# Decoder step: the second list's down matrix is loaded before its next gate matrix, the sample tile gets buffers of its own, and the second row gather waits for the first

## The diff under test

There are three edits.

1. `smp_qk`, `smp_v` and `smp_glu` are new names for `mid[:, 7168:7680]`, which nothing else uses between the projection and the load of `w_out`. The sample tile's q and k, v, and gated rows are written there and no longer in slot 0 of the rings. The waits of ACT and DVE for slot 0 to be free go, and `evac_page(0)` waits only for the prompt's stores. The load of `w_out` on SP, which overwrites the new rooms, waits for `conv_st` in their stead.
2. On SP the down matrices of step 0 are issued before the wait for `g_mm` and ahead of the gate of step 1, behind a new wait for `wu_in[1]`, the landing of the second list's up matrix.
3. On POOL a wait for `xg_in[0]`, the landing of the first gather, stands between `fetch_x(0)` and `fetch_x(1)`.

```diff
+        smp_qk = mid[:, 7168:7168 + 2 * P]
+        smp_v = mid[:, 7168 + 2 * P:7168 + 3 * P]
+        smp_glu = mid[:, 7168 + 3 * P:7168 + 4 * P]
...
                 if t == NTP - 1:
-                    sp.dma_start(new_conv_prompt[0, 0], glu_t[P - TAIL:P, s, :]).then_inc(S["conv_st"], 16)
+                    sp.dma_start(new_conv_prompt[0, 0], glu_t[P - TAIL:P, s, :]).then_inc(kv_st[s], 16)
...
+            sp.wait_ge(S["conv_st"], 16 * 5)
             sp.wait_ge(S["s_mm"], DB)
...
+            sp.wait_ge(wu_in[1], 16)
+            load_w(wd_sb, w_down, wd_in, e0, (0, None))
             sp.wait_ge(S["g_mm"], 1)
             settle(sp)
             sp.sem_inc(wg_in[0], 16)
             sp.dma_start(wg_sb[:, 1, :, :], w_gate[0, bass.ds(e1[1], 1), :, :].rearrange("a (k p) n -> p (a k) n", p=P),
                          cond=e1[1] != e0[1]).then_inc(wg_in[1], 16)
-            load_w(wd_sb, w_down, wd_in, e0, (0, None))
...
             fetch_x(0)
+            pool.wait_ge(xg_in[0], 16)
             fetch_x(1)
...
-            act.wait_ge(kv_st[s], 32 * (NTP // 2))
-            nc.scalar.activation(v_t[:, s, 0:P], bank[:, 0, 2 * P:3 * P], ACT.Copy).then_inc(S["v_done"], 1)
+            nc.scalar.activation(smp_v, bank[:, 0, 2 * P:3 * P], ACT.Copy).then_inc(S["v_done"], 1)
...
                 if n == 0:
-                    act.wait_ge(kv_st[0], 32 * 5)
-                    act.wait_ge(kv_st[1], 32 * 4)
-                    act.wait_ge(S["conv_st"], 16 * 6)
+                    act.wait_ge(kv_st[0], 32 * (NTP // 2))
+                    act.wait_ge(kv_st[1], 32 * (NTP // 2) + 16)
...
-            dve.wait_ge(kv_st[s], 32 * (NTP // 2))
-            V.tensor_tensor(qk_t[:, s, 0:2 * P].rearrange("p (h d) -> p h d", d=HD),
+            V.tensor_tensor(smp_qk.rearrange("p (h d) -> p h d", d=HD),
```

More of the change, by code:

```diff
@@ L551, in store_sample @@
                 sp.wait_ge(S["qk_done"], NT)
-                sp.dma_start(ks_out.rearrange("b (j n) -> j b n", j=4), qk_t[:, s, P:2 * P]).then_inc(kv_st[s], 16)
+                sp.dma_start(ks_out.rearrange("b (j n) -> j b n", j=4), smp_qk[:, P:2 * P]).then_inc(kv_st[s], 16)
                 sp.wait_ge(S["v_done"], NT)
-                sp.dma_start(vs_out.rearrange("b (j n) -> j b n", j=4), v_t[:, s, 0:P]).then_inc(kv_st[s], 16)
+                sp.dma_start(vs_out.rearrange("b (j n) -> j b n", j=4), smp_v).then_inc(kv_st[s], 16)
                 for j in range(4):
@@ L557, in store_sample @@
                                          [[TAIL * CC, DB], [CC, DS], [1, P]]),
-                                 glu_t[NS * j:NS * (j + 1), s, 0:P]).then_inc(S["conv_st"], 16)
+                                 smp_glu[NS * j:NS * (j + 1), :]).then_inc(S["conv_st"], 16)
             def store_mods(w):
@@ L801, in _ @@
                     pool.wait_ge(S["const_in"], 16 * N_CONST)
-                normed = qk_t[:, t % 2, 0:2 * heads * HD].rearrange("p (w h d) -> p w h d", w=2, d=HD)
+                normed = (qk_t[:, t % 2, :] if t < NTP else smp_qk).rearrange("p (w h d) -> p w h d", w=2, d=HD)
                 pool.tensor_tensor(normed, normed, qkw[:, :, :].unsqueeze(2).broadcast_to([P, 2, heads, HD]), ALU.mult)\
@@ L1156, in _ @@
                         act.wait_ge(S["qkT_st"], 32 * NTP)
-                        act.wait_ge(kv_st[1], 32 * (NTP // 2))
+                        act.wait_ge(kv_st[1], 32 * (NTP // 2) + 16)
                     else:
@@ L1363, in turn_post @@
                 for ch in range(NCH if t < NTP else 1):
-                    mm = pe.transpose(bank[:, 7, ch * P:(ch + 1) * P], glu_t[:, s, ch * P:(ch + 1) * P], identf[:, :])
+                    gated = glu_t[:, s, ch * P:(ch + 1) * P] if t < NTP else smp_glu
+                    mm = pe.transpose(bank[:, 7, ch * P:(ch + 1) * P], gated, identf[:, :])
                 mm.then_inc(S["post_ps"], 1)
@@ L1381, in turn_sample_qk @@
                 for j in range(2):
-                    pe.transpose(bank[:, 5 + j, 0:P], qk_t[:, NTP % 2, j * P:(j + 1) * P], identf[:, :])\
+                    pe.transpose(bank[:, 5 + j, 0:P], smp_qk[:, j * P:(j + 1) * P], identf[:, :])\
                         .then_inc(S["post_ps"], 1)
@@ L2009, in _ @@
             dve.wait_ge(S["post_ps"], 3 * (NTP - 2) + 1)
-            V.tensor_tensor(glu_t[:, s, 0:P], bank[:, 3, 0:P], sg_t[:, s, 0:P], ALU.mult)\
+            V.tensor_tensor(smp_glu, bank[:, 3, 0:P], sg_t[:, s, 0:P], ALU.mult)\
                 .then_inc(S["glu_done"], 1)
```

## The program it belongs to

```python
u = jnp.einsum('bnd,de->bne', h, w_in_l)                       # -> q, k, v, ca, cg, 512 columns each
q, k = rmsnorm(heads(q), qn), rmsnorm(heads(k), kn); glu = ca * jax.nn.sigmoid(cg)
att = stick_breaking(q, k, v, q_pos, k_pos, bias)               # the sample also over 1024 cached keys
cv  = conv_module(glu_ext, conv_w, conv_b, conv_ln_g, conv_ln_b) # causal, 31 taps, layer norm, swish
x   = x + gate1 * mix_merge(att, cv, w_out)
# mixture of experts: 16 experts in 4 groups, the two best of the best group per token
a = jnp.einsum('nd,edf->nef', t, wg)                            # gate  1024 x 512 per expert
b = jnp.einsum('nd,edf->nef', t, wu)                            # up    1024 x 512
act = jax.nn.silu(a) * b * gates[:, :, None]
x = x + gate2 * jnp.einsum('nef,efd->nd', act, wd)              # down  512 x 1024
```

## Baseline

| | |
|---|---|
| median of 3 | 1249.69 us |
| the profiled execution's own time | 1246.21 us |
| its span | 1244.5 us |
| PE busy | 1150.9 us (92%) |
| DVE busy | 602.6 us (48%) |
| ACT busy | 337.2 us (27%) |
| POOL busy | 252.1 us (20%) |
| DMA moved | 253.37 MB, mean 204 GB/s |

### Its profile

One profiled execution on the slowest core, in us unless ns is written; L12 is line 12 of the kernel. 1 busy time (PEld: TensorE's weight loads), 2 busy tenths in 40 slices (PEclk: granted clock), 3 DMA queues, 4 the chain that ended last, 5 costly groups with the idle time before them and its releaser, 6 DMA issues.

```text
span 1244.5 us, 19620 instructions
## 1 busy us (share of the span) xinstructions
PE 1150.9 (92%) x6769; PEld 539.9 (43%) x6769; DVE 602.6 (48%) x1161; ACT 337.2 (27%) x713; POOL 252.1 (20%) x312
## 2 busy tenths in 40 slices
PE   6999999999978798998999974899999999999996
PEld 3444444444435566665544443233333333333332
DVE  0010867787689988887965357021221221221212
ACT  2132222122037788887312221000000000000000
POOL 2011101111059500000010001123223233232322
PEclk8999999999988999999999995899999999999999
DMA  9933333322246475654843245997688876977653
GB/s 358 335 134 102 103 102 106 105 81 84 87 150 214 135 225 162 219 159 152 318 144 118 85 150 185 356 398 280 229 283 335 300 286 241 360 252 251 218 215 128
DMA packets 115859, 253.37 MB, mean 204 GB/s; under 512 B 15054, under 2 KB 29518, under 8 KB 114760
## 3 DMA queue, kind: packets, MB, share of 16 engines
q1 hardware_dynamic: 94241, 208.42, 48.1%
q0 software_dynamic: 17568, 39.35, 9.1%
q10 hardware_dynamic: 3984, 4.72, 1.1%
HBM read 399.77 MB, written 39.22 MB: 353 GB/s over the span
## 4 chain that ended last, share of the span: by engine, by line
PE 79%; DVE 6%; DMA 6%; issue 4%; ACT 3%; SPq 0%; POOL 0%; ACTq 0%; DVEq 0%; POOLq 0%
PE bank L1780 20%; PE bank L1457 20%; PE bank L1794 10%; PE bank L1648 8%; PE bank L1437 3%; DMA big<-in_w_gate_dram 2%; PE bank L1491 2%; PE bank L1531 2%; PE bank L1770 1%; PE bank L1313 1%; PE bank L1541 1%; PE bank L1519 1%; DMA big<-in_w_down_dram 1%; DVE big L2060 1%; DMA mid<-in_w_ada_dram 1%
## 5 line engine op out<-in xcount | busy, mean ns | idle before, releaser
L1780 PE MATMUL bank<-big,mid 128*64 128x512 f32 x1232 | 282.2, 598 | 2.0 <-DMA big<-in_w_gate_dram 1.9
L1457 PE MATMUL bank<-big 128*128 128x512 f32 x560 | 249.2, 598 | 0.1
L1457 PEld LDWEIGHTS bank<-big 128*128 128x128 f32 x560 | 103.6, 190 | 131.3 <-issue 131.3
L1953 DVE SCALAR_TENSOR_TENSOR cvT<-low,cw,cvT 128x256 f32<-128x256 f32 x360 | 158.3, 516 | 0.1
L1780 PEld LDWEIGHTS bank<-big,mid 128*64 128x64 f32 x1232 | 87.9, 137 | 159.7 <-issue 158.6
L1794 PE MATMUL bank<-big,mid 128*64 128x512 f32 x608 | 133.7, 592 | 1.1 <-DMA big<-in_w_down_dram 1.1
L2060 DVE TENSOR_TENSOR_SCAN big<-big 128x513 f32<-128x513 f32 (+4 forms) x96 | 91.3, 991 | 15.8 <-ACT big L1086 15.6
L2480 DVE TENSOR_TENSOR xt<-xt,bank 128x512 f32<-128x512 f32 x20 | 13.8, 688 | 152.3 <-ACT xt L1255 152.3
L1794 PEld LDWEIGHTS bank<-big,mid 128*64 128x64 f32 x608 | 44.0, 137 | 87.7 <-issue 87.7
L2499 DVE TENSOR_TENSOR mid<-bank,low 128x512 f32<-128x512 f32 x38 | 24.5, 686 | 115.2 <-PE bank L1794 85.6
L795 POOL TENSOR_TENSOR st<-st,mhalf 128x16 f32<-128x16 f32 (+1 forms) x9 | 25.2, 2801 | 252.6 <-DVE st L1984 243.8
(11 more groups left out here) (341 smaller groups left out, 1344.2 us busy)
## 6 DMA issues: line engine op xcount, KB each, us to landing
big<-in_w_gate_dram SPq DMA_DIRECT2D x42, 2048.0 KB
big<-in_w_up_dram SPq DMA_DIRECT2D x41, 2048.0 KB
big<-in_w_down_dram SPq DMA_DIRECT2D x41, 2048.0 KB
low<-in_w_ada_dram SPq DMA_DIRECT2D x32, 512.0 KB, 4.2
low<-in_cache_v_dram SPq DMA_DIRECT2D x64, 256.0 KB
big<-in_w_in_dram SPq DMA_DIRECT2D x8, 1280.0 KB, 17.2
xt<-in_x_prompt_dram SPq DMA_DIRECT2D x16, 512.0 KB, 4.8
mid<-in_w_ada_dram SPq DMA_DIRECT2D x8, 1024.0 KB, 13.9
```

The costliest lines, as they stand in the source:

```text
L1457: mm = pe.matmul(bank[:, 4 if cc == 2 else cc, :], hT[:, s, k, :], w_in_sb[:, k, cc * 512:(cc + 1) * 512], start=(k == 0), stop=(k == KD - 1))
L1780: mm = pe.matmul(bank[half, 2 * s + w, :], xgT[:, s, k, half], moving, start=(k == 0), stop=(k == KD - 1))
L1953: c.put(V.scalar_tensor_tensor(out, src, cw[:, ch, tap:tap + 1], out, ALU.mult, ALU.add))
```

## Expected

The chain was taken as 79% TensorE, so only moving its waits (attention's page copy, gate, down) would show. Terms 0 + 0 + 4.4 + 0.7 - 1.1 = +4.0 us on the median 1249.69 gave 1253.7 us, range 1249.0 to 1256.8.

## Timing with the edit

Change in run time: +0.32%.

The changed kernel takes 1252.27 us (median of 20 executions, 1248.65 to 1256.27); the kernel before takes 1249.28 us on the same chip (20 executions, 1241.98 to 1253.28). The ratio is 1.0032 with a 95% interval from 1.0021 to 1.0043, so the change costs about 4.0 us (2.6 to 5.4). The ratio is not that of the two medians, which lie 3.0 us apart; all costs in this document go by the ratio. The profiled execution after took 1253.59 us in all, with a span of 1251.8 us; before, these were 1246.21 and 1244.5. The two profiled executions are thus 7.4 us apart, more than the 4.0 us that the timed ones give, and a part of this document is about which differences of the two profiles belong to the change.

A forecast was written before the change was run, and what follows sets the result against it.

The forecast's parts named there:

- Part 1: Attention, sample tile's own buffers: ScalarE's stall goes, but VectorE sets the pace; 0 us (-1.0 to +0.5).
- rival (b): Attention: ScalarE's stall was the path, so its 7.3 us come back whole; total -3.3 us, 1246.4; chance 8%.
- Part 2: Experts' start, second gather behind first: first gains nothing, up matrix lands 1.3 us later unseen; 0 us, -1.3 as an end.
- The new waits that would have shown an error: Experts' start: a new TensorE wait for up at 779 or second gather at 782 would prove the forecast wrong.
- Part 3: Experts' start: down's bytes queue ahead of step 1's gate, which lands 4.4 us later (+2.0 to +5.2).
- The pause: Experts' start: the traffic from 776 us should pause for under 2 us.
- the 5.77 MB: Experts' start: down, gate and three gathers, 2.10 + 2.10 + 1.57 MB, that must be through before the gate has landed.
- the slowest engine: Gate's landing: the slowest DMA engine lags the mean engine by 1.0 to 2.2 us.
- The clock: TensorE's restart after the gate wait: a longer stretch at half clock costs +0.7 us (0 to +1.4).
- Given back: Experts, 826 us: the down wait of 1.1 us goes because TensorE comes there 5 us later; -1.1 us.
- Rival (a): Experts' start: idle stretch carries down, gate lands as before, only the 1.1 us wait goes; 1248.6 to 1249.7; chance 15%.
- Attention's end moves by over 1 us: Attention: a move of its end by over 1 us in the new profile would prove the forecast wrong.

The follow-up runs named there:

- e1_rooms: Kernel before with only the sample tile's own buffers added; 1248.8 us, ratio 0.9999.
- e3_gather: Kernel before with only the new wait on POOL, second gather behind the first; 1249.32 us, ratio 1.0006.
- e10_no_down: Changed kernel with the down loads put back behind the gate, new buffers and late second gather kept; 1248.23 us, ratio 0.9994.
- e2_down: Kernel before with only step 0's down loads moved ahead of step 1's gate, behind the wait for the up matrix; 1252.68 us, ratio 1.0024.
- e11_rooms_down: Changed kernel without the second gather's new wait, new buffers and down ahead of gate kept; 1252.49 us, ratio 1.0025.
- e7_swap: Kernel before with down issued ahead of the gate, but both only after the gate product; 1255.87 us, ratio 1.0052.
- e4_rooms_stage: Kernel before with the sample tile's own buffers, and ScalarE staging sequence pair 1 in cycle 2 instead of cycle 1; 1249.24 us, ratio 0.9998.
- e9_half: Kernel before with half of the second list's down matrix issued ahead of the gate, the other half behind it; 1249.2 us, ratio 1.0001.
- e5_late: Kernel before with the row gathers of steps 2 and 3 held until step 1's gate has landed; 1252.1 us, ratio 1.0026.

## Looking back

### Where the prediction held and where it missed

The time said was 1253.7 us (1249.0 to 1256.8), slower by 4.0; 1252.27 was measured, slower by 4.0 (2.6 to 5.4). The sum hides terms that were off and partly cancel, so that its meeting the 4.0 to a tenth is luck; that down ahead of the gate would cost several us is not.

**Part 1, rooms, 0.** Held: e1_rooms cost -0.1 us (-1.2 to +0.9). VectorE takes over from ScalarE as what TensorE waits for, as said, and TensorE's restart came 1.3 us earlier where 1.0 was said. The faster rival (b), with ScalarE as the path, is out.

**Part 2, gather, 0.** Held within what can be told: e3_gather cost +0.7 us (-0.9 to +2.5). The first gather gained nothing that stands out: 7.65 us alone in e3_gather and 7.66 in e10_no_down, against 7.71 with the second behind it. After's 7.21 has its like in e2_down (7.17), where the second gather was not held. Its price on the up matrix came as said, 1.3 us: from the issue of up to that of down, which waits for up to land, it is 9.65 us in after (770.57 to 780.22) and 8.3 to 8.6 in e2_down (770.82 to 779.10) and e11_rooms_down (771.94 to 780.53), where the gather was not late. The Trainium skill, "DMA: Bandwidth & Descriptors", section "Queues, rings and completion order", lets each DMA engine take turns between the queue rows; these 1.1 to 1.4 us agree with it, since the gather, issued behind the up matrix (770.64 against 770.57) and from another engine, did not wait for it to pass. The new waits that would have shown an error (up at 779, second gather at 782) are absent.

**Part 3, down ahead of gate, +4.4.** The mechanism held: e2_down alone costs 3.0 us, e10_no_down nothing, and e7_swap prices a full matrix at 5.4 us of landing. The issue times fit once they are counted from `turn_x`, which began 2.0 us later in after (770.42, before 768.46): down was said for 778.6, so 780.6, and came at 780.22; the landing was said for 797.0, so 799.0, and came at 798.69. The pause was 1.7 us, said under 2. The bytes fit as well. From 781 us, the first slice gave 0.25 MB; the remaining 5.52 of the 5.77 MB take 14.6 us at 377 GB/s, to 796.6 us, and the slowest engine was 2.1 us behind, inside the 1.0 to 2.2 assumed.

The step that missed is the size of the term as a cost. The gate was issued at 782.50, 0.9 us later than said (781.6), because in after TensorE ran the products in front of it at half clock for longer. Before, the full clock was back at 772.4 us, 3.9 us after the start of `turn_x`, as this slice shows (columns as in rows 5):

```profile
772.00:773.00 1.00, 1.00 (x6) 0.42 (x4) 0.87 (x8) 0.36 (x1) 0.00 (x0) 0.80 1.06 414
```

After, the slice from 776 shows 0.87: the full clock was back at 776.3, 5.8 us after `turn_x`. TensorE therefore came to the gate about 1 us later as well, and waited 8.9 us and not 10. This 1 us of the later restart is not shown to belong to the change: in e4_rooms_stage, with down behind the gate, the full clock came back 5.7 us after `turn_x` too. The table gives 3.3 us for the order of loads. **+4.4 was 1.1 us too much.** With it goes that the prediction gave down a lead of 1.0 us over the gate and it had 2.3 to 3.3; but at a lead of 0.8 us the gate of e7_swap landed 5.4 us later, more than the 4.4 said, so the lead alone does not account for the error.

**The clock, +0.7.** The first 16 matmuls took 5.93 us instead of 5.33: +0.6. It held on this pair, but 5.88 in e1_rooms, which has down behind the gate, is as long, and e9_half has 6.11; the row of before was a short one, and the term is not shown to belong to the change.

**Given back, -1.1.** Missed by half. The down wait at 832 us is 0.6 us, not gone, and 0.6 to 0.8 in e2_down and e11_rooms_down; TensorE comes later, but its load was also issued later (816.55).

So the terms that the runs support are 3.3 for the landing, between 0 and 0.6 for the clock and -0.5 for down, with 0 to 0.7 for the gather: 2.8 to 4.1 us, against 4.0 (2.6 to 5.4) timed.

**Rival (a), the hole carries down.** Half of it was true: e9_half (+0.1 us, -2.1 to +2.4) shows no cost for half the matrix in that stretch. An early issue is free for as many bytes as the pause has room for and no more.

**A sign that misled.** "Attention's end moves by over 1 us" was to prove the forecast wrong. The output projection's first matmul, at 602.57 us before, stands at 605.10 in after, so the sign fired. It stands at 605.38 in e2_down and 605.15 in e3_gather, which leave attention alone, and at 603.86 in e1_rooms. So it says nothing of edit 1, for which it was written. What moved the two profiles apart shows in two windows of before (columns as in rows 5), each taken 1 or 6 us earlier than the one of after, because that is how far before is ahead there:

```profile
537.00:547.00 10.00, 8.76 (x123) 6.11 (x125) 8.33 (x12) 8.11 (x18) 0.00 (x0) 1.00 0.27 77
1218.00:1226.00 8.00, 5.24 (x48) 3.94 (x48) 3.00 (x4) 0.00 (x0) 2.63 (x4) 1.00 0.57 211
```

In after the same stretches of work, from 538 and from 1224 (in the fence of windows above), show 0.83 and 0.79. In 10 us, 0.83 is a third of the time at half clock; in 8 us, 0.79 is two fifths: 3.4 us each. TensorE restarts after a short stop in both places and in both kernels: after 1.19 us at 538.54 before and at 539.53 in after, and at the second place as these lines of its timeline show, before and then after:

```profile
1221.14 5.40 PE L1850 MATMUL bank<-big,mid 128*64 128x256 f32 x48 [2.76 <-issue]
```

```profile
1226.89 7.03 PE L1855 MATMUL bank<-big,mid 128*64 128x256 f32 x48 [2.75 <-issue]
```

The same 48 matmuls behind the same stop took 1.6 us more in after, at half clock. With this the distance of the two profiles is accounted for: 2.0 us at `turn_x`, 5.75 us at this stop, 7.4 us behind its 48 matmuls and what follows them. The 3.8 us between `turn_x` and the stop are what the experts cost in this pair, beside 4.0 timed. The rest does not go with the change: e1_rooms has 5.40 us for the 48 matmuls, e3_gather, which leaves the order of loads alone, 7.09, and e10_no_down shows 0.83 and 0.79 in the two windows from 538 and 1224 and is as fast as before. Each kernel has one profile, so how often such a stretch comes in one kernel is not known, and what sets it off stays open.

### What to carry to other kernels

A load that is moved ahead of a more urgent one in the same queue costs its bytes at full rate, less the idle time that its lead really fills: here 5.4 us for 2.10 MB, less some 2.1 for a lead of about 3 us. So measure the pause in the traffic and put into it a piece of that size (half the matrix had no cost that could be measured), and only where somebody waits for that piece. And judge an edit by the interval from its own issue to its own release, over several kernels that share that place, since two whole profiles differ by several us for reasons of their own.

### What was not expected of the hardware

A granted clock at half for 3.4 us appeared in some profiles in places where TensorE was not waiting for any changed thing (538 and 1224 us above), behind stops of 1.19 and 2.75 us; in other profiles the same stops left the clock at full. Relieving a wait can raise the time: e5_late won 3.4 us at the gate and lost 3.2 us overall (1.4 to 5.1), of which a second standstill of 2.8 us with half clock behind it is the part that was found. An issue of loads can hold its queue engine: with several loads of 2 MB still moving, the two issues of the next up matrices took 7.76 us on SP in e7_swap (the line of 786.18 in its timeline), 4.58 in after and 6.73 before (issued at 787.43), where one takes 0.37 to 0.40. Nobody waited behind it here; a queue engine that had other work to issue would have been late by as much.
